# The first two key tiles are multiplied together, and the squares for the first norm move to ScalarE and VectorE

## The diff under test

- Half order: K0 and K1 are stored alternately, so that the first unit holds the upper rows of both. TensorE works through both tiles row by row (`first_tiles`), each in a PSUM bank of its own (4 and 5).
- The first unit arrives in four pieces of 256 KB, between the first pieces of x, and is split in pieces too.
- ScalarE squares all 16 tiles of x into six buffers, VectorE sums them, GpSimd does neither.
- The norm's matmuls stand after half 4 instead of half 2. K0 and K1 leave PSUM at a step of their own (`KEYS_AT`).
- The own columns start after the third key tile instead of in the second, with other counts between tiles.

The diff without the semaphores' declarations and with little context:

```diff
-POOL_SQ = list(range(0, KT, 2))
-ACT_SQ = list(range(1, KT, 2))
-SQ_AFTER = [5, 12]
+SQUARES = 6
+EARLY_SQ = {4: 0, 6: 1, 8: 2, 10: 3, 12: 4}
...
-for (_kind, _h), _follow in zip([(_kind, _h) for _kind in "KF" for _h in range(HEADS)],
-                                [(0, 0), (0, 4), (4, 0)] + [(2, 2), (3, 2), (2, 3)] * 2 + [(2, 2), (3, 2), (3, 0)] + [(0, 0)] * 4):
+OF += [("K", _h, _k) for _k in range(2) for _h in range(2)]
+for (_kind, _h), _follow in zip([(_kind, _h) for _kind in "KF" for _h in range(HEADS)][2:],
+                                [(0, 4), (4, 3)] + [(3, 2), (2, 3), (2, 2)] * 2 + [(3, 2), (4, 0)] + [(0, 0)] * 4):
     for _k in range(2):
...
 SC_AT, PT_AT = [], []
+KEYS_AT = []
 for _h in range(HEADS):
     SC_AT.append(max([LAST["K", _h] + 2, AQ_T[_h // GH] + 1] + [x + 2 for x in SC_AT[-1:]]))
+    KEYS_AT.append(max([LAST["K", _h] + 1] + [x + 1 for x in SC_AT[_h - 2:_h - 1] if _h >= 2]))
     PT_AT.append(max([step_after(SC_AT[-1], 3.5)] + [x + 1 for x in PT_AT[-1:]]))
...
         score_at = cursor[0]
-        sq = [put(f"sq{i}", [P, S]) for i in range(3)]
-        sq_sum = [put(f"sq_sum{i}", [P, S]) for i in range(2)]
+        sq = [put(f"sq{i}", [P, S]) for i in range(SQUARES)]
+        sq_sum = put("sq_sum", [P, S])
         cursor[0] = score_at
...
-            if n < 4:
-                return first_in[n], 16
+            if 2 <= n < 4:
+                return first_in[n - 2], 16
             if n >= HALVES - 2:
...
             return low_ring[slot_of[n // 2]][:, at:at + HW]
+        def tile_bank(t):
+            return bank[4 + t if t < 2 else t % 2]
...
-            load_x(0)
-            load_half(0)
-            for i in range(1, 4):
-                load_x(i)
-            load_half(1)
+            def load_piece(i, part):
+                cols = slice(i * HW + part * HW // 2, i * HW + (part + 1) * HW // 2)
+                sp.dma_start(ring[0][:, cols], w_all[0][:, cols]).then_inc(piece_in[2 * part + i], 16)
+            for part in range(2):
+                load_x(part)
+                load_piece(0, part)
+                load_piece(1, part)
+            load_x(2)
+            load_x(3)
+            load_half(2)
+            load_half(3)
             for i in range(4, 8):
                 load_x(i)
-            load_half(2)
-            load_half(3)
             for u in range(2, HALVES // 2):
...
             nc.gpsimd.memset(eps[:], EPS).then_inc(consts, 1)
-            nc.gpsimd.memset(sq_sum[0][:], 0.0).then_inc(sq_added[0], 1)
-            for i, m in enumerate(POOL_SQ):
-                pool.wait_ge(x_in[m // 2], 16)
-                pool.wait_ge(sq_added[0], i + 1)
-                nc.gpsimd.tensor_tensor(sq[0][:], xs[:, m, :], xs[:, m, :], ALU.mult).then_inc(sq_ready[0], 1)
-                pool.wait_ge(sq_ready[0], i + 1)
-                nc.gpsimd.tensor_tensor(sq_sum[0][:], sq_sum[0][:], sq[0][:], ALU.add).then_inc(sq_added[0], 1)
...
+            def high_piece(i, part):
+                cols = slice(part * HW // 2, (part + 1) * HW // 2)
+                act.wait_ge(piece_in[2 * part + i], 16)
+                nc.scalar.activation(w_hi[i][:, cols], raw(i)[:, cols], ACT.Copy).then_inc((piece_hi, hi_ready)[part], 1)
             def square(m):
-                i = ACT_SQ.index(m)
-                if i >= 2:
-                    act.wait_ge(sq_added[1], i)
-                nc.scalar.activation(sq[1 + i % 2][:], xs[:, m, :], ACT.Square).then_inc(sq_ready[1], 1)
+                if m >= SQUARES:
+                    act.wait_ge(sq_added, max(1, m - SQUARES))
+                nc.scalar.activation(sq[m % SQUARES][:], xs[:, m, :], ACT.Square).then_inc(sq_ready, 1)
...
                                      scale=gain[:, 0, m:m + 1]).then_inc(nh_ready, 1)
-                if m == 1:
-                    high(0)
-                if m == 9:
-                    high(1)
-                if m in SQ_AFTER:
-                    square(ACT_SQ[SQ_AFTER.index(m)])
-            high(2)
-            for m in ACT_SQ[len(SQ_AFTER):]:
+                if m == 0:
+                    high_piece(0, 0)
+                    high_piece(1, 0)
+                if m == 3:
+                    high_piece(0, 1)
+                    high_piece(1, 1)
+                if m == 7:
+                    high(2)
+                    high(3)
+                if m in EARLY_SQ:
+                    square(EARLY_SQ[m])
+            for m in range(len(EARLY_SQ), 8):
                 square(m)
-            high(3)
+            high(4)
+            for m in range(8, 12):
+                square(m)
+            high(5)
+            for m in range(12, KT):
+                square(m)
             act.dma_start(ident[:], eye).then_inc(const_in, 16)
...
             act.dma_start(conv_c[:], conv).then_inc(const_in, 16)
-            high(4)
-            high(5)
             high(6)
...
+            def low_piece(i, part):
+                cols = slice(part * HW // 2, (part + 1) * HW // 2)
+                dve.wait_ge(*((piece_hi, i + 1) if part == 0 else (hi_ready, i + 1)))
+                nc.vector.tensor_tensor(low_part(i)[:, cols], raw(i)[:, cols], w_hi[i][:, cols].bitcast(F32),
+                                        ALU.subtract).then_inc((piece_lo, lo_ready)[part], 1)
             def window_low(m):
...
                     dve.wait_ge(f_prep, t - HEADS)
-                nc.vector.tensor_tensor(dst[:], bank[t % 2][:], rstd[:], ALU.mult).then_inc(tile_read, 1)
+                nc.vector.tensor_tensor(dst[:], tile_bank(t)[:], rstd[:], ALU.mult).then_inc(tile_read, 1)
...
-            nc.vector.memset(sq_sum[1][:], 0.0).then_inc(sq_added[1], 1)
-            def add_square(i):
-                dve.wait_ge(sq_ready[1], i + 1)
-                dve.wait_ge(sq_added[1], i + 1)
-                nc.vector.tensor_tensor(sq_sum[1][:], sq_sum[1][:], sq[1 + i % 2][:], ALU.add).then_inc(sq_added[1], 1)
+            def add_square(m):
+                dve.wait_ge(sq_ready, m + 1)
+                if m > 1:
+                    dve.wait_ge(sq_added, m - 1)
+                nc.vector.tensor_tensor(sq_sum[:], sq[0][:] if m == 1 else sq_sum[:], sq[m % SQUARES][:],
+                                        ALU.add).then_inc(sq_added, 1)
                 window_low(m)
-                if m == 1:
-                    low(0)
-                if m == 9:
-                    low(1)
-                if m in SQ_AFTER:
-                    add_square(SQ_AFTER.index(m))
-            low(2)
-            for i in range(len(SQ_AFTER), len(ACT_SQ)):
-                add_square(i)
-            dve.wait_ge(sq_added[0], len(POOL_SQ) + 1)
-            dve.wait_ge(sq_added[1], len(ACT_SQ) + 1)
-            nc.vector.tensor_tensor(sq_sum[1][:], sq_sum[1][:], sq_sum[0][:], ALU.add).then_inc(sq_added[1], 1)
-            low(3)
+                if m == 0:
+                    low_piece(0, 0)
+                    low_piece(1, 0)
+                if m == 3:
+                    low_piece(0, 1)
+                    low_piece(1, 1)
+                if m == 7:
+                    low(2)
+                    low(3)
+            for m in range(1, 8):
+                add_square(m)
             low(4)
+            for m in range(8, 12):
+                add_square(m)
             low(5)
+            for m in range(12, KT):
+                add_square(m)
             low(6)
...
                 for hd in range(HEADS):
-                    if n == LAST["K", hd] + 1:
+                    if n == KEYS_AT[hd]:
                         keys(hd)
...
                 t = i + (HEADS if kind == "F" else 0)
-                out = bank[t % 2][:]
-                if k == 0 and t >= 2:
+                out = tile_bank(t)[:]
+                if k == 0 and t >= 4:
                     pe.wait_ge(tile_read, t - 1)
                     kt = 8 * k + kk
-                    if n < 2:
-                        pe.wait_ge(nl_ready, kt + 1)
                     hi, lo = parts(n, kk, P)
                 return mm
+            def first_tiles(k):
+                for kk in range(8):
+                    kt = 8 * k + kk
+                    pe.wait_ge(nl_ready, kt + 1)
+                    for i in range(2):
+                        n = 2 * k + i
+                        pe.wait_ge(*((piece_lo, i + 1) if kt < 4 else (lo_ready, n + 1)))
+                        out = tile_bank(i)[:]
+                        hi, lo = parts(n, kk, P)
+                        nc.tensor.matmul(out, hi, a_hi[:, kt, :], start=kt == 0, stop=False)
+                        nc.tensor.matmul(out, hi, a_lo[:, kt, :], start=False, stop=False)
+                        mm = nc.tensor.matmul(out, lo, a_hi[:, kt, :], start=False, stop=kt == KT - 1)
+                        if kk == 7:
+                            mm.then_inc(half_done, 1)
...
-                pe.wait_ge(sq_added[1], len(ACT_SQ) + 2)
-                nc.tensor.matmul(bank[7][:], ones[:], sq_sum[1][:], start=True, stop=True)
+                pe.wait_ge(sq_added, KT - 1)
```

(23 more changed lines are left out.)

## What the kernel has to compute

```python
def rmsnorm(x, g):
    xf = x.astype(jnp.float32)
    y = xf * lax.rsqrt(jnp.mean(xf * xf, axis=-1, keepdims=True) + EPS)
    return (y * g.astype(jnp.float32)).astype(x.dtype)

# D_MODEL = 2048, SEQ = 512, 8 + 8 heads of 128, D_FF = 5632
a = rmsnorm(h, norm_mix[i])
proj = a @ w_in[i]
hq, hf, hi, hg, aq, ak, av = jnp.split(proj, split_idx, axis=-1)
y_hg = hgrn2_mixer(hq, hf, hi, hg, lb_all[i], hg_norm[i])
y_att = chunk_attention(aq, ak, av, rel_bias[i])
h = h + jnp.concatenate([y_hg, y_att], axis=-1) @ w_out[i]
h = h + conv_ffn(rmsnorm(h, norm_ffn[i]), w_up[i], conv_w[i], conv_b[i], w_down[i])
gate = jax.nn.sigmoid(rmsnorm(h, norm_ple[i]) @ w_ple_gate[i])
h = h + gate * (p[i] @ w_ple_proj[i])
return rmsnorm(h, final_norm)
```

## Baseline

| | before |
|---|---|
| median of 3 runs | 998.59 us (996.57 to 999.22) |
| profiled execution, its own time | 999.01 us |
| span of its slowest core (core 3) | 997.2 us |
| spans of the 8 cores | 990.9 to 997.2 us |
| mean granted TensorE clock, by core | 0.980 to 0.985 |
| PE busy | 925.0 us (93%) |
| DVE busy | 690.7 us (69%) |
| ACT busy | 573.2 us (57%) |
| POOL busy | 121.6 us (12%) |
| DMA | 241.00 MB, mean 242 GB/s |

### Profiler output for the unedited kernel

One profiled execution on the slowest core, in us unless ns is written; L12 is line 12 of the kernel. 1 busy time (PEld: TensorE's weight loads), 2 busy tenths in 40 slices (PEclk: granted clock), 3 DMA queues, 4 the chain that ended last, 5 costly groups with the idle time before them and its releaser, 6 DMA issues.

```text
span 997.2 us, 10869 instructions; the slowest of 8 cores (990.9 to 997.2 us)
## 1 busy us (share of the span) xinstructions
PE 925.0 (93%) x4106; PEld 632.0 (63%) x4106; DVE 690.7 (69%) x759; ACT 573.2 (57%) x743; POOL 121.6 (12%) x93
## 2 busy tenths in 40 slices
PE   3889999999999999999999999999999989877775
PEld 2666777777888888888865555555555554445342
DVE  7885565665653423232279889999988999878887
ACT  5363445556222112212267788888788887766785
POOL 7200000000000000000000033333333330000012
PEclk9899999999999999999999999999999999997998
DMA  9673455655221222238689999999999999999993
GB/s 266 198 238 131 167 208 174 207 198 182 85 85 44 83 85 85 106 130 290 243 268 321 346 343 333 340 342 343 331 339 343 334 337 343 345 323 346 342 338 102
DMA packets 35374, 241.00 MB, mean 242 GB/s; under 512 B 4470, under 2 KB 4854, under 8 KB 7158
## 3 DMA queue, kind: packets, MB, share of 16 engines
q1 hardware_dynamic: 33872, 237.52, 70.1%
q10 hardware_dynamic: 1450, 2.80, 1.1%
HBM read 239.77 MB, written 0.52 MB: 241 GB/s over the span
## 4 chain that ended last, share of the span: by engine, by line
PE 59%; DVE 20%; DMA 11%; ACT 6%; issue 2%; ACTq 1%; SPq 0%; DVEq 0%
DVE ring_lo L823 15%; DMA ring<-in_weights 11%; PE bank L1207 6%; PE bank L1193 6%; PE bank L1209 6%; PE bank L1208 6%; PE bank L1194 6%; PE bank L1195 6%; PE bank L1174 5%; PE bank L1175 5%; PE bank L1176 5%; ACT w_hi L532 3%; DVE a_lo L828 2%; PE bank L1222 1%; ACT tap L654 1%
## 5 line engine op out<-in xcount | busy, mean ns | idle before, releaser
L823 DVE TENSOR_TENSOR ring_lo<-ring,w_hi 128x1024 fp32r<-128x1024 f32 x414 | 506.2, 1262 | 190.9 <-ACT w_hi L532 189.6
L532 ACT ACTIVATE w_hi<-ring 128x1024 fp32r<-128x1024 f32 x414 | 417.2, 1057 | 258.7 <-PE bank L1195 109.9
L1207 PE MATMUL bank<-w_hi,n_hi 128*66 128x512 f32 x352 | 139.1, 395 | 0.4 <-DVE n_lo L1023 0.4
L1208 PE MATMUL bank<-w_hi,n_lo 128*66 128x512 f32 x352 | 138.3, 393 | 0.0
L1209 PE MATMUL bank<-ring_lo,n_hi 128*66 128x512 f32 x324 | 127.3, 393 | 0.0
L1174 PE MATMUL bank<-a_hi,w_hi 128*128 128x512 f32 x256 | 106.3, 415 | 19.0 <-DVE ring_lo L823 15.1
L499 POOL TENSOR_TENSOR tap<-tap,tap 128x256 f32<-128x256 f32 x22 | 36.4, 1653 | 673.9 <-DVE tap L1033 673.9
L1176 PE MATMUL bank<-a_hi,ring_lo 128*128 128x512 f32 x256 | 102.9, 402 | 0.0
L1175 PE MATMUL bank<-a_lo,w_hi 128*128 128x512 f32 x256 | 102.8, 402 | 0.0
L1193 PE MATMUL bank<-w_hi,a_hi 128*128 128x512 f32 x256 | 102.5, 400 | 0.0
L1195 PE MATMUL bank<-ring_lo,a_hi 128*128 128x512 f32 x256 | 101.0, 395 | 0.0
(11 more groups left out here) (209 smaller groups left out, 1097.2 us busy)
## 6 DMA issues: line engine op xcount, KB each, us to landing
ring<-in_weights SPq DMA_DIRECT2D x204, 1024.0 KB, 15.6
middle<-in_weights SPq DMA_DIRECT2D x12, 1024.0 KB, 19.4
xs<-in_x SPq DMA_DIRECT2D x8, 512.0 KB, 11.4
ring<-in_weights SPq DMA_DIRECT2D x6, 512.0 KB, 17.4
early<-in_weights SPq DMA_DIRECT2D x3, 1024.0 KB, 12.9
bias<-in_bias ACTq DMA_DIRECT2D x1, 1056.0 KB
h<-in_x_own ACTq DMA_DIRECT2D x1, 528.0 KB
gain_row<-in_gain_rows ACTq DMA_DIRECT2D x1, 512.0 KB, 7.0
```

What stands on the lines that cost most here:

```text
L532: nc.scalar.activation(w_hi[n % NHIGH][:], raw(n), ACT.Copy).then_inc(hi_ready, 1)
L823: nc.vector.tensor_tensor(low_part(n), raw(n), w_hi[n % NHIGH][:].bitcast(F32), ALU.subtract).then_inc(lo_ready, 1)
L1207: nc.tensor.matmul(out, x_hi[:, kt, t0:t1], hi, start=kt == 0, stop=False)
L1208: nc.tensor.matmul(out, x_lo[:, kt, t0:t1], hi, start=False, stop=False)
```

## Measured

New time over old: 0.9869, so faster.

| | before | after |
|---|---|---|
| median, 4 runs each | 998.26 us (996.57 to 999.22) | 986.10 us (985.86 to 987.74) |
| ratio after / before | | 0.9869 (95% interval 0.9852 to 0.9887) |
| span of the slowest core | 997.2 us | 985.9 us |
| spans of the 8 cores | 990.9 to 997.2 us | 980.5 to 985.9 us |
| TensorE's start on the first value tile, median of 8 cores | 292.2 us | 281.0 us |

The changed kernel is faster by 12.2 us (998.26 - 986.10), 1.3%. The last three rows say where: the lead is 11.2 us when TensorE turns to the values, and 11.4 and 11.2 us at the next two marks. All of it is made in the first stage, and the later stages hand it on.

The account below looks back on a forecast made before the run. Up to about 60 us operand preparation, not TensorE, was taken to bound the kernel. TensorE's 174 matmuls at 57 instead of 68.4 us gave 11 us, handed on whole: 998.6 - 11 = 987.6 us, range 982.5 to 993.

Parts of the forecast that it names:

- VectorE's pieces at the short duration: Operand preparation, first stage: with GpSimd off the squares, a_lo pieces take 0.69 instead of 1.58 us, some 13 us less.
- The input sets the start: First stage: input arrives at 1.83 us per 512 KB, the last piece of x at about 26.5 us.
- the first four halves end at about 35 us: First two key tiles: TensorE, started at 9 to 10 us, runs nearly without gaps until about 35 us.
- The wait behind the norm: After two more key halves, at 47 us: TensorE waits about 3 us for the seventh low part, near 51.7.
- the late roots: At the norm: roots wait for ScalarE's constants and squares until about 47 us; the reciprocal then takes 3.26 us.
- 174 matmuls: First stage, TensorE: 174 matmuls done at 57 us, against about 68.4 us before, 11 us earlier.
- The 68.4 us: Kernel before: time for 174 matmuls, from 136 done at 60 us and 45 more by 70.
- The whole lead is handed on: Key, value and later stream-bound stages: no later gap loses the 11 us, so they shift whole.
- The rival: Kernel's end: the memory stream sets it, the head start is lost, the norm adds 3 us, 1002 us; slower 0.02.
- six matmuls to a row of x: First two key tiles: each arriving row of x feeds six matmuls, 1.4 us, keeping TensorE nearly without gaps.

## Afterwards

### Why the prediction was right, and where it was not

**The main cause.** The 12.2 us (998.26 to 986.10) come mainly from two parts of the change. GpSimd is off the squares, which lets VectorE prepare TensorE's operands at full pace; and the long third key tile stands where the norm is made, which gives TensorE work meanwhile. By TensorE's start on the first value tile (292.2 us before, 281.0 after, so 11.2 us of lead), moving the squares alone, with the short own halves where they were, gave 4.8 us (287.4). With the own columns behind the third key tile and the norm one half later as well it was 10.4 us (281.8), so 5.6 more. The row-by-row order of the first two key tiles with its input in pieces, which completes the change, gave the last 0.8, too little to be sure of. Taking either main part away from the whole change fits this: with GpSimd's squares added again beside the changed kernel, unread, TensorE reached the values 6.3 us later, and the kernel took 0.9937 of the time before instead of 0.9869; with the own columns back ahead of the third key tile it reached them 7.4 us later and took 0.9964 (the changed kernel's ratio is from other runs than these two). The kernel before with nothing but the later own columns was not run.

**VectorE's pieces at the short duration, some 13 us less for a_lo: right in the duration, too large in the sum.** They take 0.69 us in a row, and four of them had taken 1.58 each while GpSimd worked. But not all 16 were slow before: together they took 21.4 us before and 11.5 after (medians of 8 cores), so 9.9 us less and not 13. With GpSimd's squares left out of the kernel before, a piece took 0.69 us as well. The cause is thus shown both ways: taking GpSimd away gave the short time, putting it back gave 1.48. The Trainium skill states the mechanism, in SBUF — State Buffer, "Who interferes with whom": a VectorE instruction with two inputs in SBUF contends with a GpSimd instruction that reads SBUF. The trace agrees: a_lo (from xs and a_hi) and the sums are of that kind, and a sum of two tiles took 1.52 us beside GpSimd before and 0.68 without it. The section also says that ScalarE never waits on anyone; two a_hi pieces took 1.34 us before and 1.32 after.

**The input sets the start, and the first four halves end at about 35 us: right.** They ended at 34.8. TensorE started at 8.55 us and lost 0.98 us on the way. One sum on the way is off by half a us: the prediction's own rate puts the last piece of x at 27.0 us (25.16 + 1.83), not at 26.5.

**The wait behind the norm: wrong in its place and in its reason.** The prediction had TensorE end the next two key halves at 47 us, wait about 3 us for the seventh low part, which it put behind the reciprocal, and then follow VectorE for three halves; and it put the late roots down to ScalarE's constants. VectorE made the seventh low part from 43.1 to 44.3 us, ahead of the reciprocal; only the eighth came behind it, at 51.1. ScalarE was ready and waited 0.92 us for TensorE. The wait moved ahead: 1.06 us for the fifth low part and 1.27 us for VectorE's last sum, since the 15 sums ran from 29.2 to 42.9 us. On core 1 the norm's 12 matmuls (the prediction counted 6) then took 2.2 us instead of the 1 us that was allowed, and the granted clock was 0.66 from 43 to 48 us. So the second of those halves ended at 52.1 us instead of 47, after the reciprocal, and there was no wait behind it. The two errors cancel, and that is luck: 174 matmuls were through at 55.9 us (median of 8 cores), against 57 foretold. The 68.4 us that the prediction took for the kernel before was late too, as it was read from its slowest core; the median of 8 cores is 66.3. The gain at that mark is 10.4 us instead of 11.

**The whole lead is handed on: right.** 11.2 us at the values, 11.4 at the up-projection, 11.2 at the down-projection. The rival, that the memory stream takes the lead back and the kernel ends at 1002 us, did not happen: the weight transfers of the later stages were issued earlier by as much. On core 1, TensorE started the down-projection 7.0 us earlier (799.2 to 792.2), and the run of weight transfers issued just ahead of it also began 7.0 us earlier (796.66 to 789.65).

**What the prediction did not see.** It counted six matmuls to a row of x as a gain of its own. They do bring the first four halves to 34.8 us instead of about 39.5 (the median start of the norm's matmuls with the tiles in turn, 45.1, less 5.6 for one half), but in the changed kernel the norm's matmuls wait for VectorE's sums until 42.9 us, and most of that lead is lost there. By the medians the kernel with the tiles in turn took 986.52 us and the changed one 986.10, but from different groups of runs; by ratio they are 0.9901 (0.9886 to 0.9916) and 0.9869 (0.9852 to 0.9887), and by the start of the values 0.8 us apart. The row-by-row order is thus worth something between 0.4 and some 3 us; the runs do not settle it closer. Beside a busy GpSimd it seems to be worth more: the changed kernel with the even tiles' squares back on GpSimd still had 6.0 us of lead at the values (286.2), and it was made ahead of the norm, for TensorE was through with its first four halves and the wait behind them at 42.9 us, against 49.7 before (medians of 8 cores, 1.8 us of the norm's matmuls in the latter). Nor did the prediction name the place of the own columns as a term, though its sum stood on it: moving the squares alone, with short own halves behind the norm, gave only 4.8 us by the values, half of the 9.6 us that the same kernel gains when GpSimd's squares are simply left out. In the kernel before there was little to gain by that place: on six of its eight cores TensorE waited 0.4 to 0.6 us behind the norm. The move of the squares puts the norm late against TensorE: with the squares moved alone the reciprocal ended at 48.8 us (core 0), against 43.9 (core 3) with GpSimd's squares left out, and the wait behind it was 2.2 to 3.7 us on the eight cores.

### What to carry to other kernels

Where VectorE feeds the critical engine, compare the duration of one and the same form of instruction with GpSimd busy and with GpSimd idle before counting GpSimd's time as free: here 25 us of GpSimd work made VectorE's pieces more than twice as long. Work that moves onto the feeding engine comes back in the next wait that depends on it (here the norm), so give the engine that ends last a long independent piece to do across that wait. An earlier start of a stage is worth only what the next wait leaves of it.

### What the runs showed of the hardware

- GpSimd's work costs VectorE much more than VectorE's costs GpSimd. A VectorE a_lo piece of 128 x 512 went from 0.69 to 1.48 us (1.58 in the kernel before); a GpSimd multiply of the same size took 1.04 us with VectorE idle and 1.31 us beside it.
- The clock could fall at the norm where TensorE came to it with waits behind it. In the changed kernel, core 1, after idle times of 1.06 and 1.27 us and with the norm's narrow matmuls (2 columns each) just done, the granted clock was 0.66 from 43 to 48 us, so partly on the lower of its two levels, 1.2 instead of 2.4 GHz, and the matmuls came every 0.43 us instead of 0.23. Five of the eight cores lost clock so (0.66 to 0.83 in that stretch); the other three had like waits (0.88 and 1.28 us on core 0) and stayed at 1.00. The three had 174 matmuls through at 54.0 to 54.8 us, the five at 55.9 to 57.2, and the order was the same at the first value tile (279.2 to 280.0 against 281.0 to 282.4 us). With the tiles in turn, TensorE reached the norm without a wait, its matmuls took 1.8 us instead of 2.2, and the stretch from 40 to 50 us stood at 1.00 on all eight cores. What decides between the cores the runs do not show.
